# The first two query tiles of a pair of heads as one step of the attention stage

## Chip, cores and metric

One core of one Trainium2 chip. Times are device microseconds of that core; the span is the profiled execution from its first to its last instruction. TensorE is PE (its weight loads PEld), VectorE is DVE, ScalarE is ACT, GpSimd is POOL, SyncE is SP.

## The reference, cut to what matters

Two layers, run for 512 prompt tokens and 64 tokens of a second request. Each layer projects x to 3584 columns, runs band attention (8 heads of 64) beside retention (4 heads of 128), projects out, and ends with a SwiGLU feed-forward. The attention of the prompt is

```python
logits = einsum("bnqhd,bnkhd->bnhqk", qc, kb) * (HEAD_DIM_A ** -0.5) + bias   # own 64-frame chunk and 8 before
logits = where(valid, logits, NEG_INF)
p = softmax(logits, axis=-1)
o = einsum("bnhqk,bnkhd->bnqhd", p, vb)
```

With 512 tokens, a query tile t of 128 rows sees the key tiles 0 to t. The 64 tokens of the second request see 512 cached keys and 64 new ones.

## The kernel before

Everything is in fp32. A product with weights is made of three passes over 128 x 128 weights split into a high and a low part (`hi_of` by ACT, `lo_of` by DVE, L1053), with 288 tokens in a pass. The input projection has 28 units of 128 columns; in its second half a unit is cut into two half units of 24 passes each (PE L1901). Its last stages are woven with attention: an unrolled loop over steps k, in which each engine has its own order.

An item (`ITEMS_A`) is a pair of heads p and a tile t: four query tiles (t = 0 to 3, scores 128(t+1) wide for each of the two heads) and the decode tile (t = 4). There are 4 pairs, so 20 items and 22 steps in a layer. In step k:

- PE: `scores(k)` (L1951) into banks 2 and 3, after the minima of item k-1 (`biased`) have freed them; a half unit; `probs(k-1)` (L1973, transposes of the scaled weights through banks 4 and 5); `values(k-2)` (L1993; decode L1998 and L2001). For the decode item scores (L1958 to L1960) come behind the half unit ("late"). `cache_keys(p)` (L1938) transposes the cached keys at the end of the step of tile 2.
- DVE: `add_bias(k)` (L1260), one instruction for each head that adds the bias and takes the minimum; `half_unit(k-1)`, which rotates (L1186 to L1190, or one multiplication, L1197) what PE left and, for the first half of a unit, makes the low part of the next unit's weights (L1053); `scale_probs(k)` (L1269, L1273).
- ACT: `exponentials(k)` (L759) once `biased` is there, `probs_out(k-1)` (L744) once PE has transposed, and `hi_of` of the next unit (L634). In step 0 it also copies five transposed key tiles out (`tok_copy`, L658), which PE makes in `to_tokens` (L1803) behind the first half unit; the fifth uses the bank of the first and waits for its copy.

There is no half unit in the step of tile 3 (`AT_A` leaves out k % 5 == 3), so the 18 half units of this loop lie in 18 of 22 steps. A `wait_apart` is one or more semaphore waits and an increment of a semaphore on the engine's own queue; `probs`, `values` and the decode `scores` begin with one, the `scores` of query tiles with plain waits.

POOL reloads the bias strips, cached keys and cached values of a pair when the counts `biased`, `kct_ps` and `pv_done` say that the pair two before (for keys: one before) is through.

Of the kernel before, what the change touches and what calls it, by code (L numbers as in the profile page):

```python
# [92 lines left out]
def build(nc, x_prompt, x_sample, cache_k, cache_v, state_in, norm_mix, w_in, q_norm, k_norm, rel_table,  # L93
# [3 lines left out]
    with ctx:  # L97
# [125 lines left out]
        inv = sb("inv", [P, TT])  # L223
        least = sb("least", [P, RING, 2])
        sums = sb("sums", [P, RING, 2])
        rsum = sb("rsum", [P, RING, 2])
        bn = sb("bn", [P, TT, 6])
# [145 lines left out]
        PAIRS = HA // 2  # L373
        ITEMS_A = [(p, t) for p in range(PAIRS) for t in range(TT)]
        NA = len(ITEMS_A)
# [172 lines left out]
        def _(pool):  # L548
# [13 lines left out]
            for l in range(DEPTH):  # L562
                def load_strips(p):
                    if p >= RING:

                        wait_apart(pool, (biased, NA * l + TT * (p - RING + 1)))
                    for hh in range(2):
                        window = lines[bass.ds(l * HA + 2 * p + hh, 1), 0:STRIP]
                        src = bass.AP(tensor=window.tensor, offset=window.offset, ap=[[1, P], [1, STRIP]])
                        pool.dma_start(strips[p % 2][:, hh, :], src).then_inc(strip_loaded[p % 2], 16)  # L570
# [15 lines left out]
                def load_cached_values(p):  # L586
                    if p >= RING:

                        wait_apart(pool, (pv_done, NA * l + TT * (p - RING + 1)))
                    pool.dma_start(vc_tok[:, p % RING, :, :], cache_of(cache_v, p)).then_inc(vc_loaded[p % RING], 16)  # L590
# [38 lines left out]
        def _(eng):  # L629
# [55 lines left out]
            for l in range(DEPTH):  # L685
# [42 lines left out]
                def attn_out(p):  # L728

                    eng.wait_ge(pv_done, NA * l + TT * (p + 1))  # L730
                    nc.scalar.activation(q_rev[:, p, 0:SEQ].rearrange("p (t q) -> p t q", t=QT),
                                         backwards(ps[:, 6, :].rearrange("p (t q) -> p t q", t=QT), P), ACT.Copy)
                    nc.scalar.activation(q_rev[:, p, SEQ:TOK], backwards(ps[:, 7, 0:DEC], DEC), ACT.Copy).then_inc(ot_out, 1)

                def probs_out(k):

                    p, t = ITEMS_A[k]
# [4 lines left out]
                    if t < QT:  # L742
                        w = P * (t + 1)
                        nc.scalar.activation(pt[:, k % 2, :, 0:w], ps[:, 4:6, 0:w], ACT.Copy).then_inc(pt_out, 1)  # L744
                    else:
                        nc.scalar.activation(pt[:, k % 2, 0, :], ps[:, 4, :], ACT.Copy)
                        nc.scalar.activation(pt[0:DEC, k % 2, 1, 0:P], ps[0:DEC, 5, 0:P], ACT.Copy).then_inc(pt_out, 1)

                def exponentials(k):

                    p, t = ITEMS_A[k]
# [4 lines left out]
                    if t < QT:  # L756
                        for hh in range(2):
                            e = sc[:, k % 2, hh, 0:P * (t + 1)]
                            last = nc.scalar.activation(e, e, ACT.Exp, scale=-1.0, bias=least[:, k % 2, hh:hh + 1],  # L759
                                                        accum_out=sums[:, k % 2, hh:hh + 1])  # L760
                    else:
# [287 lines left out]
        def _(dve):  # L1049
# [85 lines left out]
            for l in range(DEPTH):  # L1135
# [92 lines left out]
                def decode_queries(p):  # L1228
# [4 lines left out]
                    if p >= RING:  # L1233
                        dve.wait_ge(s_ps, NA * l + TT * (p - RING + 1))
                    nc.vector.tensor_copy(qbd[0:DA, p % 2, 0:DA], q_rev[0:DA, p, SEQ:TOK])
                    nc.vector.tensor_copy(qbd[DA:P, p % 2, DA:P], q_rev[DA:P, p, SEQ:TOK]).then_inc(qbd_ready, 1)

                def add_bias(k):

                    p, t = ITEMS_A[k]  # L1240
                    waits = [(s_ps, NA * l + k + 1)]
                    if t == 0:
                        waits.append((strip_masked, PAIRS * l + p + 1))
# [4 lines left out]
                    strip = strips[p % 2]  # L1248
                    for hh in range(2):
                        if t < QT:  # L1250
                            r, w = slice(0, P), P * (t + 1)
                            src, bias, dst = ps[:, 2 + hh, 0:w], strip[:, hh, STRIP - w:STRIP], sc[:, k % 2, hh, 0:w]
                            c = hh
                        else:
# [9 lines left out]
                def scale_probs(k):  # L1264

                    p, t = ITEMS_A[k]
                    n = 2 if t < QT else 1
# [3 lines left out]
                    for hh in range(n):  # L1271
                        e = sc[:, k % 2, hh, 0:P * (t + 1)] if t < QT else sc_dec[:, k % 2, 0:TOK]
                        last = nc.vector.tensor_scalar(e, e, rsum[:, k % 2, hh:hh + 1], None, ALU.mult)  # L1273
                    last.then_inc(p_scaled, 1)
# [459 lines left out]
        def _(pe):  # L1734
# [117 lines left out]
            for l in range(DEPTH):  # L1852
# [77 lines left out]
                def cache_keys(p):  # L1930

                    pe.wait_ge(kc_loaded, 16 * PAIRS * l + 16 * (p + 1))
                    if p:

                        pe.wait_ge(s_ps, NA * l + TT * p)
                        pe.wait_ge(ot_out, PAIRS * l + p)
# [4 lines left out]
                def scores(k):  # L1941
                    p, t = ITEMS_A[k]
                    keys = qk[:, 4 + p, :]

                    waits = [(biased, NA * l + k)] if k else []
                    if t < QT:
                        for semaphore, count in waits:
                            pe.wait_ge(semaphore, count)
                        for hh in range(2):
# [13 lines left out]
                def probs(k):  # L1963

                    p, t = ITEMS_A[k]
# [4 lines left out]
                    if t < QT:  # L1970
# [9 lines left out]
                def values(k):  # L1980

                    p, t = ITEMS_A[k]
                    waits = [(pt_out, NA * l + k + 1)]
                    if t == 0 and p:

                        waits.append((ot_out, PAIRS * l + p))
                    if t == QT:
                        waits.append((vc_loaded[p % RING], 16 * (PAIRS // RING) * l + 16 * (p // RING + 1)))
                    wait_apart(pe, *waits)
                    if t < QT:  # L1990
                        for s in range(t + 1):
                            for hh in range(2):
                                last = nc.tensor.matmul(ps[head_rows(hh), 6, tok(t)], va[:, s, DA * (2 * p + hh):DA * (2 * p + hh) + DA],  # L1993
                                                        pt[:, k % 2, hh, P * s:P * s + P], start=s == 0, stop=s == t)
                    else:
# [346 lines left out]
```

## Time and profile before

| | |
|---|---|
| median of 3 runs | 1427.09 us (1427.07 to 1427.19) |
| the profiled execution's own time | 1427.94 us |
| its span | 1425.9 us |
| PE busy | 1417.3 us, 99% |
| DVE busy | 1002.2 us, 70% |
| ACT busy | 623.2 us, 44% |
| granted clock of TensorE, of full speed | 0.999 |
| the attention loop | 120.9 to about 229 us, and again from 821.7 us |

A step's place on PE is read best from start to start: the durations of neighbouring matmuls overlap, the differences of their starts do not. Idle time of DVE or ACT costs nothing by itself.

### The profile page before, as it was taken

What the parts mean: (1) busy time and instruction counts of PE and PEld (TensorE: products, weight loads), DVE (VectorE), ACT (ScalarE), POOL (GpSimd) and SP (SyncE); (2) the same over time, 40 slices, a digit from 0 to 9 for tenths busy, and PEclk for the clock granted to TensorE, in tenths of its full rate; (3) what the DMA queues carried; (4) which work ended last, traced back from release to release, by engine and by line L of the source; (5) the groups of instructions that cost most, each with busy time, mean ns of one, the idle gap of its engine ahead of it and who ended that gap; (6) DMA issues with size and microseconds to landing.
All of it is one profiled execution on the core that took longest, in us unless ns stands there. A gap on an engine that the chain in (4) does not pass through costs nothing.

```text
span 1425.9 us, 29063 instructions
## 1 busy us (share of the span) xinstructions
PE 1417.3 (99%) x10910; PEld 1376.4 (97%) x10910; DVE 1002.2 (70%) x1946; ACT 623.2 (44%) x1097; POOL 46.9 (3%) x89
## 2 busy tenths in 40 slices
PE   9999999999999999999999999999999999999999
PEld 8998889999999999999999988899999999999998
DVE  7348755879998359995442777567899963799832
ACT  5223445746554125553222245456465531355421
POOL 2001100100000000000010011001000000000000
PEclk9999999999999999999999999999999999999999
DMA  8223421332333223323253253115133332333332
GB/s 243 80 66 116 130 60 49 124 103 77 101 88 110 83 74 91 102 79 102 70 148 89 60 159 93 46 53 164 54 103 94 88 102 61 95 109 92 94 92 74
DMA packets 226511, 136.22 MB, mean 96 GB/s; under 512 B 4777, under 2 KB 220513, under 8 KB 226417
## 3 DMA queue, kind: packets, MB, share of 16 engines
q1 hardware_dynamic: 220240, 113.82, 28.5%
q0 software_dynamic: 5936, 20.82, 4.6%
q8 instruction: 60, 0.98, 0.3%
q10 hardware_dynamic: 240, 0.32, 0.1%
q14 instruction: 35, 0.28, 0.1%
HBM read 122.04 MB, written 8.18 MB: 91 GB/s over the span
## 4 chain that ended last, share of the span: by engine, by line
PE 96%; DVE 3%; issue 1%; ACT 1%; DVEq 0%; ACTq 0%
PE ps L1753 37%; PE ps L2164 34%; PE ps L1901 13%; PE ps L1951 2%; PE ps L1993 1%; PE ps L1973 1%; PE ps L1803 1%; PE ps L2244 1%; DVE sc L1260 1%; PE ps L2044 0%; DVE lo_of L1053 0%; PE ps L1811 0%; PE ps L2053 0%; PE ps L2071 0%; PE ps L1998 0%
## 5 line engine op out<-in xcount | busy, mean ns | idle before, releaser
L1753 PE MATMUL ps<-act,hi_down 128*128 128x288 f32 x1364 | 271.9, 295 | 0.0
L1753 PE MATMUL ps<-mix,hi_of 128*128 128x288 f32 x1216 | 243.7, 296 | 1.1 <-DVE lo_of L1053 1.0
L1753 PEld LDWEIGHTS ps<-act,hi_down 128*128 128x128 f32 x1364 | 218.4, 188 | 0.0
L1901 PE MATMUL ps<-mix,hi_of 128*128 128x288 f32 x1024 | 211.3, 300 | 0.0
L1753 PE MATMUL ps<-act,lo_down 128*128 128x288 f32 x682 | 201.0, 295 | 0.0
L1753 PEld LDWEIGHTS ps<-mix,hi_of 128*128 128x128 f32 x1216 | 194.3, 188 | 2.0 <-DVE lo_of L1053 1.5
L1753 PE MATMUL ps<-mix,lo_of 128*128 128x288 f32 x608 | 179.1, 295 | 0.0
L1901 PEld LDWEIGHTS ps<-mix,hi_of 128*128 128x128 f32 x1024 | 162.6, 188 | 10.4 <-issue 8.0
L1901 PE MATMUL ps<-mix,lo_of 128*128 128x288 f32 x512 | 150.8, 295 | 0.0
L901 ACT ACTIVATE hi_S<-sum_S 128x512 fp32r<-128x512 f32 x176 | 106.5, 628 | 95.3 <-DVE sum_S L1477 93.7
L2164 PE MATMUL ps<-sums_a,hi_A 128*128 128x288 f32 x704 | 142.7, 295 | 0.2
L2164 PE MATMUL ps<-sums_b,hi_S 128*128 128x288 f32 x704 | 142.5, 295 | 0.0
L2164 PE MATMUL ps<-sums_a,hi_S 128*128 128x288 f32 x704 | 142.2, 295 | 0.0
L1599 DVE TENSOR_TENSOR work<-ps,row_f 128x576 f32<-128x576 f32 x31 | 23.5, 758 | 148.8 <-PE ps L1753 148.8
L1753 PEld LDWEIGHTS ps<-act,lo_down 128*128 128x128 f32 x682 | 128.0, 188 | 0.0
L1483 DVE TENSOR_TENSOR lo_S<-sum_S,hi_S 128x512 fp32r<-128x512 f32 x176 | 116.2, 682 | 0.7 <-ACT hi_S L901 0.7
L634 ACT ACTIVATE hi_down<-raw_down 128x1408 fp32r<-128x1408 f32 x32 | 44.2, 1381 | 162.5 <-PE ps L1753 160.4
L1753 PEld LDWEIGHTS ps<-mix,lo_of 128*128 128x128 f32 x608 | 114.1, 188 | 0.0
L1053 DVE TENSOR_TENSOR lo_of<-raw_of,hi_of 128x1024 fp32r<-128x1024 f32 x72 | 88.0, 1222 | 36.0 <-ACT hi_of L634 35.8
L2164 PEld LDWEIGHTS ps<-sums_a,hi_A 128*128 128x128 f32 x704 | 112.6, 188 | 0.6 <-issue 0.6
L2164 PEld LDWEIGHTS ps<-sums_a,hi_S 128*128 128x128 f32 x704 | 112.7, 188 | 0.0
L2164 PEld LDWEIGHTS ps<-sums_b,hi_S 128*128 128x128 f32 x704 | 112.6, 188 | 0.0
(272 smaller groups left out, 2698.0 us busy)
## 6 DMA issues: line engine op xcount, KB each, us to landing
raw_of<-in_w_in SPq DMA_DIRECT2D x56, 512.0 KB, 3.8
raw_down<-in_w_down SPq DMA_DIRECT2D x32, 704.0 KB, 4.6
pair_raw<-in_w_gate SPq DMA_DIRECT2D x42, 512.0 KB, 4.0
pair_raw<-in_w_up SPq DMA_DIRECT2D x42, 512.0 KB, 5.2
raw_of<-in_w_out SPq DMA_DIRECT2D x16, 512.0 KB, 4.1
mix<-att POOLq DMA_DIRECT2D x8, 576.0 KB, 5.8
strip_even<-bias_lines POOLq DMA_DIRECT2D x8, 320.0 KB, 5.9
strip_odd<-bias_lines POOLq DMA_DIRECT2D x8, 320.0 KB, 5.5
```

The costliest lines, as they stand in the source:

```text
L634: nc.scalar.activation(dst[slot][:], src[slot][:], ACT.Copy).then_inc(hi_done, 1)
L901: nc.scalar.activation(f_hi[name].rearrange("p k n -> p (k n)"), src, ACT.Copy).then_inc(f_hi_done, 1)
L1053: nc.vector.tensor_tensor(dst[slot][:], src[slot][:], high[slot][:].bitcast(F32), ALU.subtract).then_inc(lo_done, 1)
L1260: last = nc.vector.tensor_tensor_reduce(out=dst, in0=src, in1=bias, scale=1.0, scalar=3e38, op0=ALU.add, op1=ALU.min, accum_out=least[r, k ...
L1483: nc.vector.tensor_tensor(f_lo[name].rearrange("p k n -> p (k n)"), src, f_hi[name].rearrange("p k n -> p (k n)").bitcast(F32), ALU.subtra ...
L1599: nc.vector.tensor_tensor(halves(work[:, 1, :]), dense(s), halves(row_f[:]), ALU.mult).then_inc(down_scaled, 1)
L1753: last = nc.tensor.matmul(ps[:, bank + half, 0:HALF], weights(w, slot, nk)[:, k, :], tile[:, part, HALF * half:HALF * half + HALF], start= ...
L1803: last = nc.tensor.transpose(ps[0:tok_rows(group, t), tok_bank(group, t), P * j:P * j + P], tiles[:, j, cols], ident)
L1901: last = nc.tensor.matmul(ps[:, half_bank(i), 0:HALF], weights(w, n % 2, KD)[:, k, :], mix[:, k, part, HALF * half:HALF * half + HALF], st ...
L1951: last = nc.tensor.matmul(ps[:, 2 + hh, 0:P * (t + 1)], q_rev[hr, p, tok(t)], keys[hr, 0:P * (t + 1)], start=True, stop=True)
L1973: last = nc.tensor.transpose(ps[:, 4 + hh, P * s:P * s + P], sc[:, k % 2, hh, P * s:P * s + P], ident)
L2164: last = nc.tensor.matmul(ps[:, bank, 0:HALF], (f_hi, f_lo)[w][name][:, k, :], tile[:, at, k, part, :], start=start and k + i == 0, stop=k ...
```

## The change

Tiles 0 and 1 of a pair become one item; an item now carries a tuple of tiles. There are 16 items and 18 steps in a layer, and each step holds a half unit. In the merged item, tile 0's scores lie in columns 0 to 127 of a head's bank, tile 1's in columns 128 to 383, and the small tensors of minima and sums have four columns. The number and the shapes of the matmuls, the minima, exponentials and scalings stay; the transposes of both tiles go in one group (3 for each head) and so do the value products (12 passes), one `probs_out` copies 384 columns for both heads, and one reciprocal takes four columns.

`cache_keys` stands at the end of the step of tile 3 now (k % 4 == 2), and ACT copies it out at the start of the decode step. The step of tile 3 has a half unit between its scores and `probs` of tile 2. In the decode step DVE runs `half_unit(k-1)` ahead of `add_bias(k)`; in the others the order stays. The counts of `biased`, `pv_done` and `s_ps` that other engines and POOL wait for go by 4 items to a pair instead of 5.

```diff
-        ITEMS_A = [(p, t) for p in range(PAIRS) for t in range(TT)]
+        TILES_A = ((0, 1), (2,), (3,), (QT,))
+        IA = len(TILES_A)
+        ITEMS_A = [(p, tiles) for p in range(PAIRS) for tiles in TILES_A]
...
-        AT_A = [k for k in range(STEPS_A) if k % TT != QT - 1]
+        AT_A = list(range(STEPS_A))
...
+        def keys_of(tiles):
+
+            at = [sum(P * (u + 1) for u in tiles[0:i]) for i in range(len(tiles) + 1)]
+            return [(t, slice(at[i], at[i + 1])) for i, t in enumerate(tiles)]
...
-                        wait_apart(pool, (biased, NA * l + TT * (p - RING + 1)))
+                        wait_apart(pool, (biased, NA * l + IA * (p - RING + 1)))
...
                 for k in range(STEPS_A):
-                    if k >= TT + 2 and (k - 2) % TT == 0:
-                        attn_out((k - 2) // TT - 1)
-                    if k % TT == 3 and k < NA:
-                        cache_keys(k // TT)
+                    if k >= IA + 2 and (k - 2) % IA == 0:
+                        attn_out((k - 2) // IA - 1)
+                    if k % IA == IA - 1 and k < NA:
+                        cache_keys(k // IA)
...
                 for k in range(STEPS_A + 1):
-                    if k < NA:
+                    late = k < NA and k % IA == IA - 1
+                    if k < NA and not late:
                         add_bias(k)
                     if k - 1 in AT_A:
                         half_unit(PRE + AT_A.index(k - 1))
-                    if k % TT == 1 and k < NA:
-                        decode_queries(k // TT)
+                    if late:
+                        add_bias(k)
+                    if k % IA == 1 and k < NA:
+                        decode_queries(k // IA)
...
-                        for hh in range(2):
-                            hr = head_rows(hh)
-                            last = nc.tensor.matmul(ps[:, 2 + hh, 0:P * (t + 1)], q_rev[hr, p, tok(t)], keys[hr, 0:P * (t + 1)],
-                                                    start=True, stop=True)
+                        for t, some in keys_of(tiles):
+                            for hh in range(2):
+                                hr = head_rows(hh)
+                                last = nc.tensor.matmul(ps[:, 2 + hh, some], q_rev[hr, p, tok(t)], keys[hr, 0:P * (t + 1)],
+                                                        start=True, stop=True)
...
                         for hh in range(2):
-                            for s in range(t + 1):
+                            for s in range(keys_of(tiles)[-1][1].stop // P):
                                 last = nc.tensor.transpose(ps[:, 4 + hh, P * s:P * s + P], sc[:, k % 2, hh, P * s:P * s + P], ident)
...
                 for k in range(STEPS_A):
-                    late = k % TT == QT
+                    late = k % IA == IA - 1
...
-                    if k % TT == 2 and k < NA:
-                        cache_keys(k // TT)
+                    if k % IA == 2 and k < NA:
+                        cache_keys(k // IA)
```

## Rows read from the trace of the kernel before

**Rows 1.** The page, part 1: busy us, share, instructions.

```profile
PE 1417.3 (99%) x10910; PEld 1376.4 (97%) x10910; DVE 1002.2 (70%) x1946; ACT 623.2 (44%) x1097; POOL 46.9 (3%) x89
```

**Rows 2.** Waits of PE, longest first: us in total, times, longest.

```profile
PE ps L1811 <- DVE row_f L1091: 1.7, 1, 1.7
```

**Rows 3.** Idle time before the weight loads of L1951: releaser, us, times.

```profile
  DVE least L1260: 2.2, 6
```

**Rows 4.** Timeline of PE, second pair: start us, us, instructions.

```profile
170.40 0.49 PE L1951 MATMUL ps<-qk,q_rev 64*128 64x128 f32 x4
170.82 0.53 PE L1901 MATMUL ps<-mix,hi_of 128*128 128x288 f32 x2
...
174.09 0.60 PE L1976 MATMUL ps<-cst,sc 128*128 128x128 f32 x4
...
175.76 0.70 PE L1951 MATMUL ps<-qk,q_rev 64*128 64x256 f32 x4
176.39 0.53 PE L1901 MATMUL ps<-mix,hi_of 128*128 128x288 f32 x2
...
179.69 0.38 PE L1973 MATMUL ps<-cst,sc 128*128 128x128 f32 x2
180.00 0.69 PE L1998 MATMUL ps<-pt,vc_tok 128*64 128x64 f32 x16
...
185.00 0.60 PE L1973 MATMUL ps<-cst,sc 128*128 128x128 f32 x4
185.52 0.44 PE L1993 MATMUL ps<-pt,va 128*64 128x128 f32 x4
185.89 0.66 PE L1938 MATMUL ps<-cst,kc_tok 128*128 128x128 f32 x4
186.48 1.13 PE L1951 MATMUL ps<-qk,q_rev 64*128 64x512 f32 x4
187.54 0.88 PE L1973 MATMUL ps<-cst,sc 128*128 128x128 f32 x6
188.35 0.66 PE L1993 MATMUL ps<-pt,va 128*64 128x128 f32 x8
188.94 0.53 PE L1901 MATMUL ps<-mix,hi_of 128*128 128x288 f32 x2
...
193.27 1.05 PE L1973 MATMUL ps<-cst,sc 128*128 128x128 f32 x8
194.24 0.88 PE L1993 MATMUL ps<-pt,va 128*64 128x128 f32 x12
195.26 0.49 PE L1951 MATMUL ps<-qk,q_rev 64*128 64x128 f32 x4
```

**Rows 5.** Timeline of DVE, second pair: minima, rotation, low part, scaling.

```profile
177.39 0.45 DVE L1186 TENSOR_TENSOR qk_ret<-ps,rcos 128x288 f32<-128x288 f32 x1
...
179.19 1.22 DVE L1053 TENSOR_TENSOR lo_of<-raw_of,hi_of 128x1024 fp32r<-128x1024 f32 x1
...
187.85 0.69 DVE L1260 CUSTOM_DVE_ANT_0 sc<-ps,strip_even 128x512 f32<-128x512 f32 x1 [2.11 <-PE ps L1951]
...
190.95 0.88 DVE L1273 TENSOR_SCALAR sc<-sc,rsum 128x512 f32<-128x512 f32 x2
...
193.66 0.75 DVE L1260 CUSTOM_DVE_ANT_0 sc<-ps,strip_even 64x576 f32<-64x576 f32 x1 [1.82 <-PE ps L1960]
```

**Rows 6.** Timeline of all engines, first steps of layer 0.

```profile
123.60 0.28 DVE L1260 CUSTOM_DVE_ANT_0 sc<-ps,strip_even 128x128 f32<-128x128 f32 x1
...
124.14 0.40 ACT L759 ACTIVATE sc<-sc,least 128x128 f32<-128x128 f32 x1 [9.26 <-DVE least L1260]
...
124.65 2.34 PE L1803 MATMUL ps<-cst,qk 128*128 128x128 f32 x20
...
125.28 2.52 ACT L658 ACTIVATE vr<-ps 128x512 f32<-128x512 f32 x5 [0.27 <-PE ps L1803]
...
128.64 0.51 ACT L759 ACTIVATE sc<-sc,least 128x256 f32<-128x256 f32 x1
```

More of the change, by code:

```diff
@@ L223, in build @@
         inv = sb("inv", [P, TT])
-        least = sb("least", [P, RING, 2])
-        sums = sb("sums", [P, RING, 2])
-        rsum = sb("rsum", [P, RING, 2])
+        least = sb("least", [P, RING, 4])
+        sums = sb("sums", [P, RING, 4])
+        rsum = sb("rsum", [P, RING, 4])
         bn = sb("bn", [P, TT, 6])
@@ L735, in probs_out @@
                 def probs_out(k):
-                    p, t = ITEMS_A[k]
+                    p, tiles = ITEMS_A[k]
                     eng.wait_ge(pt_ps, NA * l + k + 1)
@@ L741, in probs_out @@
                         eng.wait_ge(pv_done, NA * l + k - 1)
-                    if t < QT:
-                        w = P * (t + 1)
+                    if tiles[0] < QT:
+                        w = keys_of(tiles)[-1][1].stop
                         nc.scalar.activation(pt[:, k % 2, :, 0:w], ps[:, 4:6, 0:w], ACT.Copy).then_inc(pt_out, 1)
@@ L749, in exponentials @@
                 def exponentials(k):
-                    p, t = ITEMS_A[k]
+                    p, tiles = ITEMS_A[k]
                     eng.wait_ge(biased, NA * l + k + 1)
@@ L755, in exponentials @@
                         eng.wait_ge(sums_inv, NA * l + k - 1)
-                    if t < QT:
-                        for hh in range(2):
-                            e = sc[:, k % 2, hh, 0:P * (t + 1)]
-                            last = nc.scalar.activation(e, e, ACT.Exp, scale=-1.0, bias=least[:, k % 2, hh:hh + 1],
-                                                        accum_out=sums[:, k % 2, hh:hh + 1])
+                    if tiles[0] < QT:
+                        for i, (t, some) in enumerate(keys_of(tiles)):
+                            for hh in range(2):
+                                e, c = sc[:, k % 2, hh, some], 2 * i + hh
+                                last = nc.scalar.activation(e, e, ACT.Exp, scale=-1.0, bias=least[:, k % 2, c:c + 1],
+                                                            accum_out=sums[:, k % 2, c:c + 1])
                     else:
@@ L1238, in add_bias @@
                 def add_bias(k):
-                    p, t = ITEMS_A[k]
+                    p, tiles = ITEMS_A[k]
                     waits = [(s_ps, NA * l + k + 1)]
-                    if t == 0:
+                    if tiles[0] == 0:
                         waits.append((strip_masked, PAIRS * l + p + 1))
@@ L1248, in add_bias @@
                     strip = strips[p % 2]
-                    for hh in range(2):
+                    for i, hh in [(i, hh) for i in range(len(tiles)) for hh in range(2)]:
+                        t, some = keys_of(tiles)[i]
                         if t < QT:
                             r, w = slice(0, P), P * (t + 1)
-                            src, bias, dst = ps[:, 2 + hh, 0:w], strip[:, hh, STRIP - w:STRIP], sc[:, k % 2, hh, 0:w]
-                            c = hh
+                            src, bias, dst = ps[:, 2 + hh, some], strip[:, hh, STRIP - w:STRIP], sc[:, k % 2, hh, some]
+                            c = 2 * i + hh
                         else:
@@ L1264, in scale_probs @@
                 def scale_probs(k):
-                    p, t = ITEMS_A[k]
-                    n = 2 if t < QT else 1
+                    p, tiles = ITEMS_A[k]
+                    n = 2 * len(tiles) if tiles[0] < QT else 1
                     dve.wait_ge(exped, NA * l + k + 1)
@@ L1270, in scale_probs @@
                     dve.wait_ge(sums_inv, NA * l + k + 1)
-                    for hh in range(n):
-                        e = sc[:, k % 2, hh, 0:P * (t + 1)] if t < QT else sc_dec[:, k % 2, 0:TOK]
-                        last = nc.vector.tensor_scalar(e, e, rsum[:, k % 2, hh:hh + 1], None, ALU.mult)
+                    for c in range(n):
+                        t, some = keys_of(tiles)[c // 2]
+                        e = sc[:, k % 2, c % 2, some] if t < QT else sc_dec[:, k % 2, 0:TOK]
+                        last = nc.vector.tensor_scalar(e, e, rsum[:, k % 2, c:c + 1], None, ALU.mult)
                     last.then_inc(p_scaled, 1)
@@ L1933, in cache_keys @@
                     if p:
-                        pe.wait_ge(s_ps, NA * l + TT * p)
+                        pe.wait_ge(s_ps, NA * l + IA * p)
                         pe.wait_ge(ot_out, PAIRS * l + p)
@@ L1941, in scores @@
                 def scores(k):
-                    p, t = ITEMS_A[k]
+                    p, tiles = ITEMS_A[k]
                     keys = qk[:, 4 + p, :]
                     waits = [(biased, NA * l + k)] if k else []
-                    if t < QT:
+                    if tiles[0] < QT:
                         for semaphore, count in waits:
                             pe.wait_ge(semaphore, count)
-                        for hh in range(2):
-                            hr = head_rows(hh)
-                            last = nc.tensor.matmul(ps[:, 2 + hh, 0:P * (t + 1)], q_rev[hr, p, tok(t)], keys[hr, 0:P * (t + 1)],
-                                                    start=True, stop=True)
+                        for t, some in keys_of(tiles):
+                            for hh in range(2):
+                                hr = head_rows(hh)
+                                last = nc.tensor.matmul(ps[:, 2 + hh, some], q_rev[hr, p, tok(t)], keys[hr, 0:P * (t + 1)],
+                                                        start=True, stop=True)
                     else:
@@ L1963, in probs @@
                 def probs(k):
-                    p, t = ITEMS_A[k]
+                    p, tiles = ITEMS_A[k]
                     waits = [(p_scaled, NA * l + k + 1)]
@@ L1969, in probs @@
                     wait_apart(pe, *waits)
-                    if t < QT:
+                    if tiles[0] < QT:
                         for hh in range(2):
-                            for s in range(t + 1):
+                            for s in range(keys_of(tiles)[-1][1].stop // P):
                                 last = nc.tensor.transpose(ps[:, 4 + hh, P * s:P * s + P], sc[:, k % 2, hh, P * s:P * s + P], ident)
@@ L1980, in values @@
                 def values(k):
-                    p, t = ITEMS_A[k]
+                    p, tiles = ITEMS_A[k]
                     waits = [(pt_out, NA * l + k + 1)]
-                    if t == 0 and p:
+                    if tiles[0] == 0 and p:
                         waits.append((ot_out, PAIRS * l + p))
-                    if t == QT:
+                    if tiles[0] == QT:
                         waits.append((vc_loaded[p % RING], 16 * (PAIRS // RING) * l + 16 * (p // RING + 1)))
                     wait_apart(pe, *waits)
[L1990 to L1994, printed above, removed]
+                    if tiles[0] < QT:
+                        for t, some in keys_of(tiles):
+                            for s in range(t + 1):
+                                for hh in range(2):
+                                    last = nc.tensor.matmul(ps[head_rows(hh), 6, tok(t)],
+                                                            va[:, s, DA * (2 * p + hh):DA * (2 * p + hh) + DA],
+                                                            pt[:, k % 2, hh, some.start + P * s:some.start + P * s + P],
+                                                            start=s == 0, stop=s == t)
                     else:
```

6 lines of the change are left out of this document (3 added, 3 removed).

## The prediction

> **What bounds the kernel now.** I read the page's busy times first. PE is busy for 1417.3 of 1425.9 us [rows 1], so nothing that DVE, ACT or a queue gains shows in the time unless PE waits for it, and little can be won from waits at all. The view of waits of PE says how little: six causes are named, and the first and longest is 1.7 us before the attention loop begins [rows 2]; the six together are 4.5 us. The third view is what stood idle before the score products' weight loads: 2.2 us in 6 cases behind the minima [rows 3]. That is the one place in the attention loop in which PE is held by another engine. The fourth view, the timeline of PE over one pair, carries the forecast: since PE never rests, the question is whether the same matmuls, in fewer groups, are issued in less time.
>
> **How the loop runs.** From the first score product of a pair to that of the next it is 195.26 - 170.40 = 24.86 us [rows 4]; the reader should walk down the starts and note what each group takes until the next one starts:
>
> - score products, 4 passes: 0.42 us at 128 columns, 0.63 at 256, 1.06 at 512 [rows 4]. That is 0.106, 0.16 and 0.265 us a pass, in proportion to columns plus a constant for each pass (0.053), with nothing over for the group.
> - a half unit, 24 passes: 174.09 - 170.82 = 3.27, or 179.69 - 176.39 = 3.30 [rows 4].
> - transposes: 2 take 0.31, 4 take 0.52 behind a half unit [rows 4]: 0.105 each and 0.10 for the group. Six would take 0.73 to 0.74. But the six of tile 2, which stand behind the 512-column scores, take 188.35 - 187.54 = 0.81.
> - value products: 4 passes 0.37, 8 passes 0.59 [rows 4]: 0.055 each and 0.15 for the group. Twelve would take 0.81. The twelve at 194.24 take 1.02: the 0.21 over is the wait for the decode item's minima, 6 times in the two layers, since the last pair of a layer has no scores behind it [rows 3, 4].
>
> **What the change removes on PE.** Matmuls and passes stay the same in number and shape, so only group costs count. Per pair:
>
> - transposes of tiles 0 and 1: 0.31 + 0.52 become one group of 6, 0.73: 0.10 less.
> - values of tiles 0 and 1: 0.37 + 0.59 become one group of 12, 0.81: 0.15 less.
> - transposes of tile 2: now behind a half unit, 0.74 instead of 0.81: 0.07 less.
> - scores of tiles 0 and 1: 0.42 + 0.63 in either form, since their group costs nothing: 0.
> - the half units: four for a pair as before, 3.27 to 3.30 each, and which of the two seems to hang on what stands ahead: 0, with 0.03 either way.
> - the moved `cache_keys`: 0.59 in front of scores today [rows 4], in front of a half unit then; values in front of either cost alike, so 0.
>
> Sum 0.32 a pair, a period of 24.54 us instead of 24.86, and 8 x 0.32 = 2.6 us for 4 pairs in 2 layers. The bounds of the unknown: the removed group of scores may cost nothing, as the proportion says, or as much as the removed value group, 0.15 (nearest row), another 1.2 us; I take nothing. Below, the merged groups might save nothing if their cost lay in the passes; the fit over two and over three sizes speaks against it.
>
> **What stays.** The 0.21 us behind the last values of a pair stays. Its chain is: decode scores issued until 193.27, the first minimum at 193.66, two of 0.75, and scores again at 195.26 [rows 4, 5]; between lie 8 transposes and 12 value passes, before and after. It would go only if DVE got there sooner, and it is already idle for 1.82 us ahead of it [rows 5].
>
> **What is new in the first step.** PE's `to_tokens` begins at 124.65 today and its fifth tile needs the first one's copy by ACT [rows 6]. After the change PE reaches it 0.63 later, at 125.28, and wants to start the fifth tile after 16 of its 20 transposes (0.107 each), at 127.0. ACT starts its copies only behind the exponentials of step 0, which now are four. DVE begins its minima at 123.60 in either kernel, since it comes from behind [rows 6]; two 128-column ones and the hand-over to ACT take 124.14 - 123.60 = 0.54; a 256-column one is 0.42 long (between 0.28 at 128 and 0.69 at 512 columns [rows 5, 6]) and starts 0.35 behind its neighbour, as the 128-column ones overlap by 0.07 as well; so ACT starts at 124.84, the exponentials take 2 x 0.40 + 2 x 0.51 = 1.8 to 126.7, and the first copy, a fifth of 2.52 and its tail, ends at 127.25. The fifth tile starts at 127.3: a new stall of 0.3 us, once a layer, 0.6 in all. Bounds: 0 if ACT is quicker by 0.3, and 1.2 in all if copies and hand-overs take 0.3 more. Nothing behind it is late: the transposes of the merged item wait for all five copies (done near 129.2) and are reached near 132.
>
> **What is hidden.** One `probs_out` and one reciprocal fewer a pair lie beside PE work. The merged item's chain: minima (1.1 us), exponentials (1.8), a rotation of 1.8 (177.39 to 179.19 [rows 5]) on DVE, reciprocal and four scalings (1.3) are done near 6.2 us after its scores begin, and PE wants them behind two half units, one transposition and one value group, after 10.2 us: 4 us of cover. The low part of the next unit's weights, in the step of tile 2, is done at 11.2 and its half unit begins at 12.8: 1.6 of cover, the thinnest one; in the first pair I find 0.8. POOL's loads go by the same events of the same pairs and have most of 24 us.
>
> **The reordered decode step.** Counted from tile 3's scores: PE runs scores 1.06, half unit to 4.33, transposes 5.07, values 5.88, cached keys 6.47, and half unit with decode scores (193.27 - 188.94 = 4.33) to 10.8; the decode minima can begin at 11.2. DVE: minima of tile 3 at 1.37 (0.31 behind, as 187.85 is behind 187.54), for 1.23; rotation to 4.4; scaling (0.2 + 0.88) to 5.5; then the half unit moved ahead of the minima, rotation to 7.3 and low part to 8.5 [rows 5]. So 2.7 us of cover: the reorder costs 0, and the decode step's wait for the scores covers it. Behind the minima on DVE stands the scaling of the decode item, and PE's next scores wait for them. Had the order been left, DVE would sit at the minima until 11.2 with the half unit behind it.
>
> **Sum.** -2.6 + 0.6 = -2.0 us. On the profiled execution, 1427.94 - 2.0 = 1425.9; that execution is 0.85 above the median of the runs, whose 1427.09 gives 1425.1. This is 0.14%. What a measurement of this kernel can tell from no change is 0.2%, 2.85 us.
>
> **Rivals.**
>
> 1. *DVE is late at the decode minima (slower).* Where: `half_unit(k-1)` ahead of `add_bias(k)` with its low part, which waits for ACT's high part. It decides once that chain is over 2.7 us later than above; each 1 us beyond costs 6 us, as PE meets it in six pairs, so a slower result by 2.85 us needs 2.7 + 0.8 = 3.5 us of lateness and gives 1430. For it: high part and low part follow each other across engines in that same step, since `probs_out` of tile 2 stands ahead of the high part on ACT. Against it: ACT gets the transposes at 5.1, copies 0.8, makes the high part in 1.05 and is through at 7.0, before the rotation ends at 7.3. The Trainium skill, "TensorE: Matmul & The Clock Gate", architectural detail, says that ACT and DVE are strict FIFO; by that rule nothing passes a late half unit, which is this rival, and it gives the same price. Chance 0.05.
> 2. *Group costs are larger than the differences show (faster).* If the score group also costs 0.15 and the new stall in the first step is not there: 2.6 + 1.2 = 3.8 us less, 1423.3. For it: PE's weight loads have gaps at each change of group. Against it: 0.42, 0.63 and 1.06 leave nothing for a group. Chance 0.17.
> 3. *The step saves nothing (no change).* The merged groups save their 2.6 us but the thin covers (0.8 in the first pair, 1.6 in the step of tile 2) break by a few tenths in each pair, or the first step's stall is 1.2: 1426 to 1428. Chance 0.15.
> 4. The forecast, 1424.3 to 1426.0 as its own range (0.03 a half unit either way, the stall from 0 to 1.2): 0.63.
>
> **How the numbers follow.** Faster by over 0.2% means below 1424.24: most of case 2 and a little of case 4, 0.20. Slower by over 0.2% means above 1429.94: case 1 and a rest for a wait that I did not see, 0.06. Within: 0.74. The range takes in cases 4 and 3 to 1427.4, and most of case 2 to 1423.6.
>
> **What would show it.** In the changed profile: a pair's period near 24.54 us; six transposes for the merged item in about 0.73 and twelve value passes in 0.81; the scores of tiles 0 and 1 in 1.06; the wait of scores for the minima still 6 times at 0.37; a new idle stretch of about 0.3 us in L1803 behind a copy of ACT; DVE idle for over 2 us ahead of the decode minima. A period above 24.86, or low parts or minima among the waits of PE in every pair, would make me wrong on the slow side; a period under 24.4 on the fast one.

## The result and the profile after

The changed kernel takes 1422.78 us (median of 7 runs, 1422.62 to 1423.10) against 1427.19 for the kernel before on the same chip: 4.4 us less, ratio 0.9967 with a 95% interval of 0.9958 to 0.9977. The profiled span went from 1425.9 to 1421.0 us. A repetition beside other runs of the kernel before (the control below) gave 0.9969. The forecast was 1425.1, range 1423.6 to 1427.4: the sign was right, the size less than half of what came, and the result lies 0.8 us below the range.

The page of the changed kernel, part 1; beside it stand [rows 1]: PE is as full as before, with 5.4 us less busy time for the same number of instructions.

```profile
PE 1411.9 (99%) x10910; PEld 1375.5 (97%) x10910; DVE 1000.0 (70%) x1938; ACT 621.7 (44%) x1089; POOL 47.0 (3%) x89
```

The waits of PE in the changed kernel, as [rows 2]. One line is new, the wait for ACT's first copy.

```profile
PE ps L1816 <- ACT vr L665: 0.7, 2, 0.3
```

Idle time before the weight loads of the score products, as [rows 3]: the wait for the decode minima is where it was, and as long.

```profile
  DVE least L1269: 2.2, 6
```

The timeline of PE in the changed kernel, end of the first pair and the whole second one (start us, us, instructions); it answers to [rows 4]. Read it from start to start.

```profile
120.80 0.93 PE L1965 MATMUL ps<-qk,q_rev 64*128 64x128 f32 x8
...
138.48 0.66 PE L1951 MATMUL ps<-cst,kc_tok 128*128 128x128 f32 x4
138.89 0.52 PE L1914 MATMUL ps<-mix,hi_of 128*128 128x288 f32 x2
...
145.19 0.93 PE L1965 MATMUL ps<-qk,q_rev 64*128 64x128 f32 x8
146.05 0.54 PE L1914 MATMUL ps<-mix,hi_of 128*128 128x288 f32 x2
...
149.32 0.60 PE L1990 MATMUL ps<-cst,sc 128*128 128x128 f32 x4
149.75 0.27 PE L1991 MATMUL ps<-cst,sc 128*64 128x128 f32 x1
149.96 1.09 PE L2008 MATMUL ps<-pt,va 128*64 128x128 f32 x16
150.98 0.92 PE L1965 MATMUL ps<-qk,q_rev 64*128 64x384 f32 x4
...
155.14 0.82 PE L1987 MATMUL ps<-cst,sc 128*128 128x128 f32 x6
...
156.76 1.13 PE L1965 MATMUL ps<-qk,q_rev 64*128 64x512 f32 x4
...
161.09 0.82 PE L1987 MATMUL ps<-cst,sc 128*128 128x128 f32 x6
161.84 0.88 PE L2008 MATMUL ps<-pt,va 128*64 128x128 f32 x12
162.64 0.66 PE L1951 MATMUL ps<-cst,kc_tok 128*128 128x128 f32 x4
...
168.35 0.88 PE L2008 MATMUL ps<-pt,va 128*64 128x128 f32 x12
169.37 0.93 PE L1965 MATMUL ps<-qk,q_rev 64*128 64x128 f32 x8
...
226.69 0.77 PE L2051 MATMUL ps<-cst,qk_ret 128*128 128x128 f32 x5
```

A pair's period is 169.37 - 145.19 = 24.18 us, where it was 24.86 and 24.54 were forecast. Group by group, before and after:

| per pair | before | after | saved | forecast |
|---|---|---|---|---|
| scores of tiles 0, 1 | 0.42 + 0.63 | 0.86 | 0.19 | 0 |
| transposes of tiles 0, 1 | 0.31 + 0.52 | 0.75 | 0.08 | 0.10 |
| values of tiles 0, 1 | 0.37 + 0.59 | 0.80 | 0.16 | 0.15 |
| transposes of tile 2 | 0.81 | 0.75 | 0.06 | 0.07 |
| cached keys | 0.59 | 0.41 | 0.18 | 0 |
| sum | | | 0.67 | 0.32 |

From the first query scores to retention's first transposes (L2034 before, L2051 after) the loop took 229.10 - 120.94 = 108.16 us, by these two lines of the kernel before,

```profile
120.94 0.49 PE L1951 MATMUL ps<-qk,q_rev 64*128 64x128 f32 x4
...
229.10 0.77 PE L2034 MATMUL ps<-cst,qk_ret 128*128 128x128 f32 x5
```

and takes 226.69 - 120.80 = 105.89, 2.27 less; in layer 1 it is 2.26. That is four pairs at 0.68 less what the first step lost, 0.46. Both layers give 4.5 of the 4.9 us of the span; start and end of the kernel have the rest.

Timeline of ACT and PE in the first step of the changed kernel, as [rows 6]. Sixteen transposes stream for 16 x 0.107 = 1.71 us, and the fifth tile starts 127.18 - 124.93 = 2.25 after the first: PE lost 0.54 us. The 0.34 in brackets is less, since it counts from the modelled end of the sixteenth, which overlaps what follows when nothing is waited for.

```profile
124.69 0.40 ACT L767 ACTIVATE sc<-sc,least 128x128 f32<-128x128 f32 x1 [9.94 <-DVE least L1269]
...
124.93 1.91 PE L1816 MATMUL ps<-cst,qk 128*128 128x128 f32 x16
...
126.46 2.49 ACT L665 ACTIVATE vr<-ps 128x512 f32<-128x512 f32 x5
...
127.18 0.60 PE L1816 MATMUL ps<-cst,qk 128*64 128x128 f32 x4 [0.34 <-ACT vr L665]
```

Timeline of DVE in the decode step of the changed kernel, as [rows 5]: the half unit that was moved ahead ends with its low part at 165.2, and DVE then stands idle for 2.60 us.

```profile
163.95 1.22 DVE L1061 TENSOR_TENSOR lo_of<-raw_of,hi_of 128x1024 fp32r<-128x1024 f32 x1
167.77 0.75 DVE L1269 CUSTOM_DVE_ANT_0 sc<-ps,strip_odd 64x576 f32<-64x576 f32 x1 [2.60 <-PE ps L1974]
```

### The profile page after: what moved, and what is told of

The parts are those of the page before. It is cut to its first block, busy times and chain, and to the rows that moved or that the text cites. A ratio compares the mean times of both kernels' runs of the same rounds, so it can differ in the third digit from the quotient of the medians.

```text
span 1421.0 us, 29007 instructions
## 1 busy us (share of the span) xinstructions
PE 1411.9 (99%) x10910; PEld 1375.5 (97%) x10910; DVE 1000.0 (70%) x1938; ACT 621.7 (44%) x1089; POOL 47.0 (3%) x89
## 4 chain that ended last, share of the span: by engine, by line
PE 96%; DVE 3%; ACT 0%; issue 0%; DVEq 0%; ACTq 0%
PE ps L1766 37%; PE ps L2181 34%; PE ps L1914 13%; PE ps L1965 1%; PE ps L2008 1%; PE ps L1987 1%; DVE sc L1269 1%; PE ps L1816 1%; PE ps L2061 1%; PE ps L2261 1%; DVE lo_of L1061 1%; PE ps L2070 1%; PE ps L2088 1%; PE ps L1824 0%; PE ps L2090 0%
```

## The experiments

The two entries of the table that were forecast at nothing, 0.37 us a pair and 3.0 in all, needed a cause. Theory A: PE loses time where the shape of the weights changes (64 rows for query scores, 64 columns for values, full for half units, transposes and decode scores; L2001 before, L2018 after, is 64 by 64). Along the order of the groups a pair has 16 such changes before and 12 after: the merge and the moved cached keys take out one of each kind. Theory B: it loses time at each group that starts with waits. Differences between these kernels are small beside the scatter of the runs (about 0.1%), so their verdicts rest on the length of the loop in layers 0 and 1, which repeats within 0.1 us: 108.16 and 108.10 us before, 105.89 and 105.84 changed.

**Values first.** 

> The changed kernel with one exchange on PE: in each step the value products of item k-2 go ahead of the transposes of item k-1. Same instructions, same waits, same number of groups. Theory A (PE loses time where the shape of the weights in the array changes: 64 rows for query scores, 64 columns for values, full for everything else): a value group between a half unit and transposes costs as before on both sides, but the transposes now stand in front of query scores, a change of shape more, about 0.16 us (cached keys in front of scores took 0.59 where 0.43 is streaming). 18 steps have query scores next; in 6 of these the change hides in the 0.21 us wait for the decode minima. So +1.9 us on the changed kernel's 1422.8: 1424.7 (1424.2 to 1425.7). Theory B (PE loses time at each group that begins with a semaphore wait, whatever the shapes): nothing is added, 1422.8.

```diff
+                    if k >= 2:
+                        values(k - 2)
                     if 1 <= k <= NA:
                         probs(k - 1)
-                    if k >= 2:
-                        values(k - 2)
```

Median 1423.81, ratio to before 0.9973 (0.9962 to 0.9984). The loop is 106.59 and 106.56 us: 1.42 more in all where A said 1.9 and B nothing. The timeline of PE shows where:

```profile
144.43 0.93 PE L1965 MATMUL ps<-qk,q_rev 64*128 64x128 f32 x8
...
156.27 1.13 PE L1965 MATMUL ps<-qk,q_rev 64*128 64x512 f32 x4
...
168.86 0.93 PE L1965 MATMUL ps<-qk,q_rev 64*128 64x128 f32 x8
```

The two steps in which transposes now stand in front of query scores, from the merged item to tile 3, take 156.27 - 144.43 = 11.84 us instead of 156.76 - 145.19 = 11.57: 0.27 more, or 0.13 a change where 0.16 was worked out. The other two take 12.59 instead of 12.61: the step of tile 3 has no change more, and the decode step's is hidden in the wait for the minima. The direction and the place are A's, the size in all is a quarter short.

**Waits in the half units.** 

> The changed kernel with two waits on semaphores long reached and an increment on PE's queue in the middle of each of the 36 half units of the attention loop; no shape changes there. Theory A (change of shape costs): 1422.8, at most +0.5. Theory B (waits and increments in front of a group cost 0.10 to 0.17 us): +3.6 to +6.1 us, 1426.4 to 1428.9.

```diff
                     for k in range(KD):
+                        if k == KH and PRE <= i < FIRST_R:
+                            wait_apart(pe, (const_in, 16), (x_ps, KD))
```

Median 1422.63, ratio 0.9963 (0.9950 to 0.9977). The loop is 105.89 and 105.84 us, the changed kernel's to the hundredth. The half unit in step 1 of the second pair, with the waits in its middle, is 154.50 - 151.18 = 3.32 us; without them it is 3.31 in the changed kernel:

```profile
151.18 0.54 PE L1916 MATMUL ps<-mix,hi_of 128*128 128x288 f32 x2
...
154.50 0.81 PE L1989 MATMUL ps<-cst,sc 128*128 128x128 f32 x6
```

Waits on counts long reached cost PE nothing between matmuls of one shape. B falls as it stands; waits put in at a change of shape were not tried.

**Cached keys behind the half unit, in the kernel before.** 

> The kernel before with one group moved on PE: in the step of tile 2 the transposes of the cached keys stand directly behind the half unit, ahead of the transposes and values of earlier items, instead of between values and scores of tile 3. Same groups, same waits. Theory A: values to full shape and full shape to scores become values to scores, one change fewer a pair, 0.16 to 0.18 us: -1.3 to -1.4 us, 1425.7 on 1427.1. Theory B: nothing, 1427.1.

```diff
+                    if k % TT == 2 and k < NA:
+                        cache_keys(k // TT)
                     if 1 <= k <= NA:
                         probs(k - 1)
                     if k >= 2:
                         values(k - 2)
-                    if k % TT == 2 and k < NA:
-                        cache_keys(k // TT)
```

Median 1426.52 against 1427.58, ratio 0.9991 (0.9982 to 1.0000); the loop is 107.51 and 107.50 us, 1.25 less in all than before, as A said (1.3 to 1.4). Cached keys take 184.18 - 183.74 = 0.44 us here, 0.59 before; the values ahead of the scores take 0.36, as the 0.37 ahead of the cached keys before:

```profile
183.74 0.60 PE L1938 MATMUL ps<-cst,kc_tok 128*128 128x128 f32 x4
184.18 0.60 PE L1973 MATMUL ps<-cst,sc 128*128 128x128 f32 x4
184.71 0.44 PE L1993 MATMUL ps<-pt,va 128*64 128x128 f32 x4
185.07 1.13 PE L1951 MATMUL ps<-qk,q_rev 64*128 64x512 f32 x4
```

**Scores of tile 3 in halves, in the kernel before.** 

> The kernel before with the 512-column score products of tile 3 cut into two of 256 columns: 8 passes instead of 4 in a group, columns and group count the same, 8 groups in all. The prediction's fit (a constant of 0.053 us for each score pass, none for the group): 4 x 0.053 x 8 = +1.7 us, 1428.8. The other fit of the same three sizes (no constant for the pass, 0.20 us for the group, which the changed kernel's 8 passes in 0.86 us speak for): +0.0 to +0.2, 1427.1 to 1427.3.

```diff
+                            for some in ((slice(0, 2 * P), slice(2 * P, SEQ)) if t == QT - 1 else (slice(0, P * (t + 1)),)):
-                            last = nc.tensor.matmul(ps[:, 2 + hh, 0:P * (t + 1)], q_rev[hr, p, tok(t)], keys[hr, 0:P * (t + 1)],
+                                last = nc.tensor.matmul(ps[:, 2 + hh, some], q_rev[hr, p, tok(t)], keys[hr, some],
```

Median 1427.13, ratio 0.9997 (0.9988 to 1.0006), loop 108.18 and 108.14 us. Eight passes of 256 columns take 186.72 - 185.65 = 1.07 us, four of 512 took 1.06. The constant that the prediction gave to each pass is not there; it is paid once for the group.

```profile
185.65 1.14 PE L1952 MATMUL ps<-qk,q_rev 64*128 64x256 f32 x8
186.72 0.88 PE L1974 MATMUL ps<-cst,sc 128*128 128x128 f32 x6
```

**Full shapes.** 

> The changed kernel with query scores and query values in the full shape of the array: scores contract all 128 rows of a pair (so both heads are summed in each head's logits), value products take 128 columns (both heads' values, summed over both heads' weights). Groups, waits, order and number of matmuls stay. A look at the timeline. Theory A2 (two heads in two halves of the array stream side by side, which halves the time of a pass, and the array is handed over whole only at the end of such a group): without halves a pass takes twice as long, 2 x N/2400 us, and nothing is left over for the group: merged scores 4 x 0.107 + 4 x 0.213 = 1.28 us from start to start, scores of tile 3 4 x 0.427 = 1.71, 12 value passes 1.28, 16 value passes 1.71, each within 0.04; the span is some 15 to 20 us longer. Theory of the per-group cost (a group costs 0.15 to 0.20 whatever its shape): 1.48, 1.91, 1.43 and 1.86.

```diff
-                                hr = head_rows(hh)
+                                hr = slice(0, P)
...
-                                    last = nc.tensor.matmul(ps[head_rows(hh), 6, tok(t)],
-                                                            va[:, s, DA * (2 * p + hh):DA * (2 * p + hh) + DA],
+                                    last = nc.tensor.matmul(ps[:, 6, tok(t)],
+                                                            va[:, s, 2 * DA * p:2 * DA * p + P],
...
-                                                            start=s == 0, stop=s == t)
+                                                            start=s == 0 and hh == 0, stop=s == t and hh == 1)
```

One run; the kernel leaves out the separation of the two heads. The span is 1440.6 us, 19.6 more. Its PE timeline:

```profile
144.95 1.50 PE L2008 MATMUL ps<-pt,va 128*128 128x128 f32 x12
146.29 1.48 PE L1965 MATMUL ps<-qk,q_rev 128*128 128x128 f32 x8
150.76 0.60 PE L1990 MATMUL ps<-cst,sc 128*128 128x128 f32 x4
...
153.09 1.46 PE L1965 MATMUL ps<-qk,q_rev 128*128 128x384 f32 x4
...
157.59 0.82 PE L1987 MATMUL ps<-cst,sc 128*128 128x128 f32 x6
...
164.19 0.81 PE L1987 MATMUL ps<-cst,sc 128*128 128x128 f32 x6
164.84 1.50 PE L2008 MATMUL ps<-pt,va 128*128 128x128 f32 x12
166.18 0.60 PE L1951 MATMUL ps<-cst,kc_tok 128*128 128x128 f32 x4
...
173.08 1.48 PE L1965 MATMUL ps<-qk,q_rev 128*128 128x128 f32 x8
```

Here 24 half-unit passes stream for 24 x 0.133 = 3.20 us. Merged scores with half unit take 150.76 - 146.29 = 4.47, so scores are 1.27 (streaming alone, at the doubled 2 x N/2400 a pass: 1.28); tile 2's 157.59 - 153.09 - 3.20 = 1.30 (1.28). In the changed kernel, with 64 rows, the same two sums were 149.32 - 145.19 - 3.20 = 0.93 and 155.14 - 150.98 - 3.20 = 0.96, both with 0.64 of streaming: 0.29 and 0.32 lost. Six transposes ahead of values take 0.65 instead of 0.75, twelve value passes 1.34 with 1.28 streaming instead of 0.80 with 0.64. Groups, waits and order are the same; with the shape constant, 0 to 0.07 of the 0.1 to 0.3 us is left. Of the four forecast figures, only the merged scores came within the stated 0.04: twelve value passes are 1.34 for 1.28, and sixteen value passes and the scores of tile 3 (behind decode values, which kept their shape) are 1.78 for 1.71. A per-group cost asked for 1.48, 1.91, 1.43 and 1.86. The period says the same: it is 173.08 - 146.29 = 26.79 us, 2.61 above the changed kernel's, where streaming alone adds 4.27 (5120 columns of scores and 5120 of values in a pair, each at N/2400 more). So 1.66 us a pair came back, of which 0.21 is the wait for the decode minima that the slower values cover.

**Heads in turn.** 

> The changed kernel with the score products of the merged item in the order head 0 tile 0, head 0 tile 1, head 1 tile 0, head 1 tile 1 instead of alternating heads. Same passes and columns. If the two heads' halves of the array stream side by side and start in order (A2): head 1 can start only once head 0's last pass has begun, about 0.43 us in, and the group takes 0.43 + 0.64 + 0.2 = 1.27 us instead of 0.86, 0.4 more in each of 8 pairs: the pair's period 24.6 instead of 24.17. If passes go one after the other whatever the head: 0.86 and 24.17.

```diff
-                        for t, some in keys_of(tiles):
-                            for hh in range(2):
+                        for hh in range(2):
+                            for t, some in keys_of(tiles):
```

A miss for the picture I had of the cause: the group takes 146.09 - 145.22 = 0.87 us, the period is 24.18, and the single time 1422.92.

```profile
145.22 0.93 PE L1965 MATMUL ps<-qk,q_rev 64*128 64x128 f32 x8
146.09 0.53 PE L1914 MATMUL ps<-mix,hi_of 128*128 128x288 f32 x2
```

That a pass in a half shape streams in half the time holds (merged scores 0.86 here, 1.27 in full shape), but not because the other head's pass must be its neighbour. Why it is faster, and what PE does while it changes shape, stays open.

**DVE's order left.** 

> The changed kernel with DVE's order left as it was: in the decode step the minima stand ahead of the half unit. If the low part that this half unit makes is what PE's next half unit needs, as the worked schedule says: minima from 11.2 to 12.7 us behind tile 3's scores, rotation to 14.5, low part to 15.7, while PE reaches the half unit at about 13.6: 2.1 us of wait, 8 times, +17 us: 1440 (1436 to 1444). If DVE's order does not matter (the cover is elsewhere): 1422.8.

```diff
-                    late = k < NA and k % IA == IA - 1
-                    if k < NA and not late:
+                    if k < NA:
                         add_bias(k)
...
-                    if late:
-                        add_bias(k)
```

Median 1441.11, ratio 1.0094 (1.0079 to 1.0110). Its waits of PE; behind them a row of its busy time over one pair of layer 1 (window, us, busy of PE, PEld, DVE, ACT, POOL, granted clock, DMA share, GB/s), and its PE timeline behind one of the waits:

```profile
PE ps L1912 <- DVE lo_of L1061: 13.4, 8, 2.1
```

```profile
852.00:880.00 28.00, 25.74 (x211) 22.51 (x211) 18.45 (x54) 12.04 (x29) 2.81 (x5) 0.94 0.38 123
```

```profile
882.73 0.54 PE L1912 MATMUL ps<-mix,hi_of 128*128 128x288 f32 x2 [2.13 <-DVE lo_of L1061]
...
885.24 0.68 PE L1912 MATMUL ps<-mix,hi_of 128*128 128x288 f32 x2
...
885.96 0.68 PE L1912 MATMUL ps<-mix,hi_of 128*128 128x288 f32 x2
```

Eight waits for the low part, at the place that was worked out, but 13.4 us and not 17: four of them are 2.1 us, two 1.75 and two 0.7. The rest of the loss is the clock. After four of the eight waits (once in layer 0, three times in layer 1) the granted clock falls to its lower level of 1.2 GHz for some 3 us: three passes then take 885.96 - 885.24 = 0.72 us instead of 0.40. After the other four, two of them of 2.1 us, it stays at 1.00; why is open. A pair of layer 0 without such a stretch takes 26.36 us, 2.2 more than in the changed kernel; one of layer 1 with it takes 27.89. The loops of this execution are 114.42 and 117.47 us, 20.2 more in all. The waits are alike in both layers, so two more stretches cost 3.1 us, and the four an estimated 6. That 1441 met the forecast of 1440 is in part luck. The merge with DVE's order left is 18 us slower than the changed kernel and 13 slower than the kernel before (1427.66 here): the reorder is what keeps the merge from losing time.

**Early copy.** 

> The changed kernel with the copy of the first transposed key tile put between the exponentials of tiles 0 and 1 in step 0 on ACT. If the 0.34 us wait of PE for that copy, once a layer, adds to the time one to one: -0.7 us, 1422.1. If it is hidden or comes back at the next wait: 1422.8.

```diff
+                            if i == 1 and k == 0:
+                                tok_copy(l, 1, vr, 0)
...
-                        for t in range(TT):
+                        for t in range(1, TT):
                             tok_copy(l, 1, vr, t)
```

Median 1421.81, ratio 0.9959 (0.9946 to 0.9973). The 20 transposes run on without a gap (125.07 for 2.35 us), the loop is 105.40 and 105.34 us: 0.99 less in all, where the 0.34 us wait promised 0.68. The price is the 0.54 between the starts, less a few hundredths, and not the 0.34 that the view prints.

```profile
125.07 2.35 PE L1818 MATMUL ps<-cst,qk 128*128 128x128 f32 x20
```

**Decode scores ahead.** 

> The changed kernel with cached keys transposed directly behind the half unit of tile 3's step, copied out by ACT behind that step's exponentials, the decode scores ahead of their step's half unit, and DVE's minima first in every step. If the wait of query scores for the decode minima (0.21 us, 6 times) is bound to the place of the decode scores: it goes, -1.3 us, 1421.5; the shape changes stay the same in number (full ones move among full ones, values go to decode scores instead of cached keys). If the copy of the cached keys comes too late (it has 0.8 us of cover by the rows) or the later half unit on DVE stops PE: 1422.8 or more.

```diff
                 for k in range(STEPS_A):
-                    late = k % IA == IA - 1
-                    if k < NA and not late:
+                    if k < NA:
                         scores(k)
...
-                    if k < NA and late:
-                        scores(k)
...
+                    if k % IA == 2 and k < NA:
+                        cache_keys(k // IA)
                     if 1 <= k <= NA:
                         probs(k - 1)
...
-                    if k % IA == 2 and k < NA:
-                        cache_keys(k // IA)
```

(ACT copies the cached keys out behind the exponentials of that step, and DVE's order is as in "DVE's order left".) Median 1421.96, ratio 0.9963 (0.9949 to 0.9977); the loop is 105.61 and 105.61 us, 0.51 less in all where 1.3 were expected. The wait is gone, values in front of query scores take 168.49 - 167.69 = 0.80:

```profile
162.33 0.75 PE L1969 MATMUL ps<-kc_t,qbd 128*128 128x288 f32 x2
...
167.69 0.88 PE L2005 MATMUL ps<-pt,va 128*64 128x128 f32 x12
168.49 0.93 PE L1962 MATMUL ps<-qk,q_rev 64*128 64x128 f32 x8
```

but the period, 168.49 - 144.44, only falls to 24.05, 0.13 less: the decode scores, which now stand behind values, take 163.44 - 162.33 = 1.11 instead of 1.03, and the other groups 0.01 more together. Of the 0.22 that the values gain, 0.08 goes there; why decode scores pay it behind values, where cached keys did not, is open.

**Both.** 

> The early copy and the decode scores ahead together. If both waits add up: -2.0 us on the changed kernel, 1420.8. If one takes the other's place: 1421.5 to 1422.1.

Median 1421.09, ratio 0.9955 (0.9942 to 0.9969), the best of all kernels here; the loop is 105.13 and 105.12 us, 1.48 less than the changed kernel's in all: 0.99 + 0.51, the two add up.

**Control.** 

> The changed kernel once more, on the chip of this call, as a control for the small differences: 0.9967 of the kernel before, a loop of 105.89 us in layer 0 and a period of 24.17 us.

Median 1423.09, ratio 0.9969 (0.9956 to 0.9981); the loop is 105.90 and 105.84 us, the period 24.16.

## Why the prediction missed

- *What bounds it* and *nothing DVE or ACT gains shows*: right; the whole gain lies in PE's groups, at unchanged counts.
- *Scores cost nothing for the group.* This step failed. Its support was "in proportion to columns plus a constant for each pass (0.053), with nothing over for the group". All score groups in [rows 4] have four passes, so a constant for the pass and one for the group (0.20 with 0.42, 0.63, 1.06) fit equally well; I took one for shown and left it out of the range's centre. Eight passes of 256 columns in 1.07 us decide it. Worth 0.19 a pair, 1.5 us.
- *`cache_keys`: "values in front of either cost alike, so 0".* This failed too. What follows the cached keys mattered, not what precedes them: scores (a change of shape) before, a half unit (none) now; 0.59 against 0.41. Worth 0.18 a pair, 1.4 us.
- *Transposes 0.10 and 0.07, values 0.15*: 0.08, 0.06 and 0.16. The sizes held, the reason did not: the first and the last are changes of shape that the merge removes with the groups. With the scores and the cached keys they make 0.61 of the 0.67. The 0.06 of tile 2's transposes is none: as many changes stand around that group before and after. It takes 0.81 directly behind query scores and 0.75 behind a half unit, as the forecast had read from the rows; no experiment shows the reason.
- *The first step's stall, 0.3 a layer*: right in place and cause, too small: 0.46 to 0.54. PE came to the transposes at 124.93 and not at 125.28, since the merged scores took 0.19 less and the loop began 0.14 earlier; ACT came 0.24 earlier than worked out.
- *The decode minima's wait stays*: 2.2 us in 6 cases, as before. *The reordered step has 2.7 us of cover*: 2.60. *With the order left, DVE would sit at the minima*: it did, with 2.1 us in four of eight cases. The schedule made from durations named each place where another engine holds PE.
- *Rival 2* named the missing term, a score group that costs 0.15, but asked for the first step's stall to vanish as well, and had 0.17. The range ended at most of it. The two bounds, 1.2 for scores and an unbounded 0 for the cached keys, made it too narrow.

With both failed steps at their measured 0.37 us the sum is 8 x 0.68 - 0.9 = 4.5 us, and the time 1422.6.

## What to carry to other kernels

On a PE that never rests, count the changes of shape between its groups, not the groups or their reached waits: order work so that full-shape groups stand next to each other, and merge the half-shape ones. Take the price of a wait from the starts on either side of it, not from the idle time in the view. Before a constant is put down to a pass or to a group, look for two groups with different numbers of passes; if the trace has none, keep both readings in the range. When steps are merged, walk the next engines' queues again from durations, since one order on DVE was worth 18 us here, clock included.

## What the runs showed of the hardware

- A change between weights of 64 rows or 64 columns and full ones costs PE time. By the starts of groups, with streaming taken off: full to 64 columns 0.10 us (transposes 0.53 for 0.43, "Cached keys behind the half unit"), 64 columns to anything 0.15 to 0.16 (values 0.36 and 0.37 for 0.21), full to 64 rows 0.16 (cached keys 0.59 for 0.43, before), 64 rows to full 0.21 (scores 1.06 for 0.85), or 0.29 with what the next group loses (0.93 for 0.64, changed kernel). Full to full costs 0.01 (cached keys ahead of transposes, 0.44 for 0.43) to 0.07 (full-shape values, 1.78 for 1.71).
- A transposition of 64 columns (L1991) counts as full: no time is lost ahead of it (149.75 - 149.32 = 0.43 for four transposes), and 0.10 between it and the values of the same 64 columns (149.96 - 149.75 = 0.21); ahead of full-shape values it takes 0.11 (151.20 to 151.31, "Full shapes").
- In the trace a change is an idle stretch of 0.17 to 0.33 us before the weight loads put down to "issue" (0.17 before the values at 144.18 in the changed kernel, 0.33 before the half unit at 146.05). In the full-shape kernel the first weight load starts 0.11 us ahead of its matmul (144.84 and 144.95) instead. The Trainium skill, "TensorE: Matmul & The Clock Gate", "Step-by-step: what each phase is for", says that a weight load is pulled ahead of matmuls in flight if it goes to the background buffer or to row groups that do not conflict. Between full shapes the trace agrees, and at a change of shape it shows no load pulled ahead.
- A pass of query scores or values with 64 rows or 64 columns streams at N/2400 us, one in full shape at twice that, as transposes do (0.107 at 128 columns), whatever the order of the heads. The half units' passes, whose weights are float32r, take 0.133 us for 288 columns in full shape.
- Reached waits and a semaphore increment between matmuls of one shape: 36 times, 0.00 us.
- Idle stretches of 1.75 and 2.13 us of a PE that is busy otherwise were followed by some 3 us at the granted clock's lower level of 1.2 GHz in four cases, and by none after two others of 2.12 and 2.13 us ("DVE's order left").
